# The product of the two convolved halves on GpSimd instead of VectorE, in the first pair of spans

## What was changed

For the 22 tiles of the first pair the product is issued on GpSimd, at the same place of the plan, with the same two waits. The two-column copies `head` of the next tile, for all pairs, move on GpSimd from behind `tail` (first unit after a tile) to the place of the low part (two units behind the product).

```diff
@@ VectorE
-                elif name == "product":
+                elif name == "product" and n >= FT:
                     product(n)
@@ GpSimd
+        def first_product(n):
+            w2 = 2 * WIDTH[0]
+            pool.wait_ge(ev("gelu_ready"), n + 1)
+            pool.wait_ge(ev("conv1"), n + 1)
+            pool.tensor_tensor(c[0][:, 0:w2], c[0][:, 0:w2], c[1][:, 0:w2], ALU.mult).then_inc(ev("hid_ready"), 1)
+
...
                 if name == "c12":
                     for s in (1, 0):
                         tail(n, s)
-                    if n + 1 < FT * PAIRS:
-                        for s in (0, 1):
-                            head(n + 1, s)
+                if name == "product" and n < FT:
+                    first_product(n)
+                if name == "low" and n + 1 < FT * PAIRS:
+                    for s in (0, 1):
+                        head(n + 1, s)
```

## The program it belongs to

```python
u = xn @ w_up                      # 1024 -> 2 * 2816
c = b_conv
for tap in range(3):
    c = c + w_conv[tap] * ext[:, tap:tap + S]      # ext: earlier rows, then u
a, g = jnp.split(c, 2, axis=-1)
h = gelu(a) * g                    # the product that the change is about
y = h @ w_down
```

## Baseline

| | us |
|---|---|
| median of the timed runs | 2861.37 |
| the profiled execution / its span | 2858.3 / 2856.5 |
| busy over the span: TensorE, VectorE, ScalarE, GpSimd | 2764.0, 1747.3, 1323.3, 431.2 |
| first pair (1350 to 1898, 548.0 long, with the end of the mixer's output): TensorE, VectorE, ScalarE, GpSimd busy | 525.17, 423.23, 314.80, 53.19 |
| second pair (1898 to 2380, 482.0 long): the same | 475.14, 249.46, 217.77, 45.78 |
| two neighbouring product groups on TensorE, undisturbed (start 1600.08, then 1602.01) | about 1.92 apart |
| VectorE in the first pair: product L2831, x22, mean | 0.883 |
| VectorE in the first pair: weight subtraction L2719 128x512, x215, mean | 0.700 |
| GpSimd L2989, sum of squares over 348 columns, x42, median | 0.934 |

### Profiler output for the unedited kernel

The page is one execution under the profiler, slowest core; times in us unless marked ns, Lnnn a source line. Parts: engine busy times, 40 slices in busy tenths (PEclk is TensorE's granted clock), DMA queues, the critical chain, the costliest instruction groups (busy, mean ns, idle before and its releaser), DMA issues. The chain is left out here.

```text
span 2856.5 us, 47085 instructions
## 1 busy us (share of the span) xinstructions
PE 2764.0 (97%) x17306; PEld 2646.6 (93%) x17306; DVE 1747.3 (61%) x2752; ACT 1323.3 (46%) x2520; POOL 431.2 (15%) x663
## 2 busy tenths in 40 slices
PE   8999999999999999999989999999999999999997
PEld 8888799989998989999989999999999998999997
DVE  5212167676767668877887777856544456445554
ACT  4212235454555445555655444773443366333442
POOL 2111021211112222222200000020000003001112
PEclk9999999999999999999999999999999999999998
DMA  5534266556655458777676666767665566755654
GB/s 186 195 128 144 89 206 189 187 161 217 215 165 162 134 201 254 258 265 259 219 281 208 211 212 221 252 204 250 203 200 172 188 204 198 244 185 188 205 194 120
DMA packets 373684, 569.44 MB, mean 199 GB/s; under 512 B 50578, under 2 KB 197586, under 8 KB 373458
## 3 DMA queue, kind: packets, MB, share of 16 engines
q1 hardware_dynamic: 371346, 566.31, 60.3%
q10 hardware_dynamic: 2112, 0.13, 0.0%
HBM read 415.33 MB, written 152.02 MB: 199 GB/s over the span
## 5 line engine op out<-in xcount | busy, mean ns | idle before, releaser
L2376 PE MATMUL f_ps<-f_xt,f_wh 128*128 128x348 f32 (+1 forms) x3696 | 670.6, 324 | 18.8 <-DVE both_high L2805 12.0
L2376 PEld LDWEIGHTS f_ps<-f_xt,f_wh 128*128 128x128 f32 x3696 | 604.9, 190 | 25.0 <-DVE both_high L2805 16.7
L2719 DVE TENSOR_TENSOR f_wl<-both_high,f_wh 128x512 fp32r<-128x512 f32 (+1 forms) x494 | 357.1, 736 | 203.8 <-ACT f_wh L2469 200.1
L2469 ACT ACTIVATE f_wh<-both_high 128x512 fp32r<-128x512 f32 (+1 forms) x494 | 298.8, 621 | 339.6 <-PE f_ps L2381 265.2
L2376 PE MATMUL f_ps<-f_gbuf,f_wh 128*128 128x348 f32 (+1 forms) x2112 | 383.6, 322 | 14.3 <-ACT f_ps L2582 6.3
L2381 PE MATMUL f_ps<-f_xt,f_wl 128*128 128x348 f32 (+1 forms) x1848 | 371.0, 323 | 0.0
L2376 PEld LDWEIGHTS f_ps<-f_gbuf,f_wh 128*128 128x128 f32 x2112 | 342.5, 188 | 19.9 <-ACT both_low L2587 10.0
L2381 PEld LDWEIGHTS f_ps<-f_xt,f_wl 128*128 128x128 f32 x1848 | 309.3, 189 | 0.0
L829 PE MATMUL pp<-gxh,gwh 128*128 128x416 f32 x792 | 290.9, 367 | 1.5 <-DVE gxl L778 1.3
L829 PE MATMUL pp<-gxh,gwl 128*128 128x416 f32 x792 | 279.4, 353 | 0.0
L829 PE MATMUL pp<-gxl,gwh 128*128 128x416 f32 x792 | 278.1, 351 | 0.0
(11 more groups left out here) (342 smaller groups left out, 4441.8 us busy)
## 6 DMA issues: line engine op xcount, KB each, us to landing
both_high<-in_w_up SPq DMA_DIRECT2D x220, 256.0 KB, 4.2
f_wh<-up_parts SPq DMA_DIRECT2D x176, 256.0 KB, 2.7
f_wl<-up_parts SPq DMA_DIRECT2D x176, 256.0 KB, 3.0
both_low<-in_w_gate SPq DMA_DIRECT2D x80, 512.0 KB, 4.6
up_parts<-f_wh SPq DMA_DIRECT2D x88, 256.0 KB, 2.9
up_parts<-f_wl SPq DMA_DIRECT2D x88, 256.0 KB, 3.4
both_high<-in_w_br SPq DMA_DIRECT2D x40, 512.0 KB, 4.7
both_high<-in_w_out SPq DMA_DIRECT2D x40, 512.0 KB, 4.5
```

The lines of the kernel that those rows point to most:

```text
L2376: pe.matmul(out, cut(wh, k), x(k), start=(start and k == 0 and x is xhi), stop=False, skip_group_check=not start or not stop)
L2469: act.activation(ring_slot(wh, e, w), src, ACT.Copy).then_inc(ev("w_hi"), 1)
L2719: dve.tensor_tensor(ring_slot(wl, e, w), src, ring_slot(wh, e, w).bitcast(F32), ALU.subtract).then_inc(ev("w_lo"), 1)
```

## Forecast, written ahead of the run

TensorE was taken to bound the kernel. Some 2.5 us won in the tiles, against 0 to 2 us more waiting at down-projections and nothing for the copies, led to 2859.5 us as likeliest, range 2852 to 2868.

## Timing with the edit

New time over old: 1.0019, so close to no change.

The kernel after takes 2866.01 us (median of 20 runs, 2861.01 to 2870.12), the kernel before, run beside it, 2861.58 us (20 runs, 2857.22 to 2864.65): a ratio of 1.0019, 95% interval 1.0013 to 1.0025. It is slower: by 4.4 us between the medians, by about 5.4 us by the ratio. The two profiled executions lie further apart, by 8.7 us; they are one execution of each kernel.

What follows compares the result with a forecast made beforehand.

Steps and rivals of the forecast that it cites:

- The tile's own gain: Up-projection tiles, first pair: about 0.36 us lost per tile, perhaps 0.15 us won back, 17 x 0.15 = 2.5 us.
- The wait beside GpSimd: VectorE operations with two SBUF operands stop during GpSimd's product: 0.88 us a tile given up, 0.9 to 1.1 us waiting returned.
- the start of the down-projections: First pair: the product's result arrives some 0.7 us later; waits, 2.7 us today, may grow 0 to 2 us over five starts.
- The rival forecast: Full VectorE holds off GpSimd; ScalarE 2 to 3 us late, TensorE loses 0.5 us a tile, near 2870 us; slower: 0.27.
- The copies that moved with the change: The two-column copies moved to a later place on GpSimd: claimed to cost nothing.
- the 6 us that the tiles offer: Seventeen of 22 first-pair tiles directly follow another; 17 x 0.36 = 6 us is the most that can be won.

## Looking back

### Why the prediction was wrong

The prediction was 2859.5 us, a little faster, with 2852 to 2868 as its range and 0.48 on no difference above 0.2%. The kernel got slower, by a ratio of 1.0019 (1.0013 to 1.0025): the time lies in the range, on the other side of the kernel before. That it came so near is luck: two terms were too small and partly cancelled. The tiles won 6.5 us where 2.5 were forecast, and the five stretches with a down-projection took 12.5 us more where 0 to 2 were; 5.9 of these are the clock.

**The main cause is TensorE's clock.** At the first four down-projections of the first pair TensorE stops for the low part of `h`, the operand that VectorE forms last. The stops went from 1.88, 1.25, 1.46 and 1.06 us to 1.84, 2.61, 2.71 and 2.30 us, and behind each of the four the granted clock fell from 1.00 to about 0.55, half speed, for one group of matmuls. These four groups took 14.51 us in place of 8.59, and the whole pair 495.76 in place of 489.77. With eight matmuls of no use put into each stop of the changed kernel the clock stayed at 1.00, and the time was level with the kernel before, a ratio of 0.9995 (0.9987 to 1.0004); in the kernel before the same matmuls moved nothing, 0.9999 (0.9991 to 1.0008). The Trainium skill ("TensorE: Matmul & The Clock Gate", "Part 1: The HAM clock gate") says that the array's clock is throttled by default, at 1.2 GHz, and that activity releases the throttle, to 2.4 GHz; the two levels agree with these rows, 0.54 to 0.56 and 1.00.

The profiles are single executions, and in each the clock also falls at other places (in the kernel before it is 0.66 over 1432 to 1442). All timed runs together say the same: the mean granted clock was 0.9884 over the 20 runs of the changed kernel and 0.9904 over 33 runs of the kernel before, made beside the experiments. Taken over a span of some 2860 us, that is 33.2 and 27.5 us lost to a clock below full (an estimate from these means), 5.7 us more, about the whole slowdown. With the extra matmuls the mean was 0.9907.

**The tile's own gain was real, and larger than forecast.** The prediction saw that the product on VectorE held up `c22`, the subtraction before the seventh product, and that this cost TensorE 0.36 us a tile; it expected 0.15 us of that back. TensorE's groups around it now follow at 1.92 us without a stop. In the second run of tiles the three steps from `c22` to `c22` were 14.84 + 13.80 + 12.94 = 41.58 us before and 13.97 + 14.04 + 12.38 = 40.39 after, 1.19 us less; over all 17 such steps of the first pair they were 242.8 and 236.3, 6.5 us less. That is the whole 0.36 us a tile, where 2.5 us were forecast.

**The wait beside GpSimd was right in size.** The prediction charged 0.9 to 1.1 us of waiting a tile against 0.88 us of relief. The subtraction beside the product took 1.77 us in place of 0.69, so 1.08 us, in 16 of the 22 tiles; over the pair VectorE lost 19.4 us of products and got some 17 us of longer subtractions (218 of them, 0.778 us in place of 0.700). With the product cut to two columns the subtraction was back at 0.69 us. The Trainium skill ("SBUF — State Buffer", "Who interferes with whom") states that a VectorE instruction with two SBUF inputs contends with a GpSimd instruction that reads SBUF. It also states that a VectorE instruction with at most one SBUF input, outside the 2-port modes, does not contend with GpSimd. This trace agrees on both: 1.77 us with two operands in SBUF, 0.51 us for `c22` with one in PSUM.

**The step that failed is the start of the down-projections.** The prediction had its waits at 2.7 us and let them grow by 0 to 2 us over five starts. It read only the wait that the trace named, 2.7 us in two stops, and let two more pass that were marked as issue time; all four were 5.65 us. They grew by 3.8 us, and the fifth by another 0.95. At the second to fourth, where the growth lies, TensorE came 0.84 to 0.92 us earlier, counted from the same point of its work, and the low part of `h` came 0.32 to 0.46 us later. It waits there for a down weight that is still being loaded and split, with VectorE idle for 1.55 us ahead of the split at the second, so the time that TensorE won in the run came back as a longer stop. That nearly cancels: without the 5.9 us at half the clock the pair would be 489.8 us long, as before, and the changed kernel with its clock held is level with the one before. What made it slower was priced nowhere in the prediction: one stop of some 2 us can cost another 1.4 to 1.6 us at half the clock.

**The rival forecast did not happen.** It had GpSimd held off for 5 us by a full VectorE, and ScalarE late behind it. All 22 products took 1.67 to 1.71 us; where VectorE's subtraction of a weight ran beside one, it began after the product and was the one that waited. ScalarE waited 1.28 us for one of them, without TensorE waiting in the run. The copies that moved with the change cost nothing that could be measured, as forecast: moved alone they gave 1.0004 (0.9995 to 1.0012).

What stays open is why the low part of `h` does not come earlier with the tiles. With the product cut to two columns the four stops were 6.96 us in all, against 9.46 with the whole product and 5.65 before, so about two thirds of the growth went with GpSimd's long product, in single executions. Two of the stops were still 2.51 and 2.03 us, and the gain was 2.5 us and not the 6 us that the tiles offer. The loads of the down weights end the waits in that chain, but a run that loads them earlier was not made.

### What to carry to other kernels

Work that is taken off a busy engine pays only if what ends the stage moves too: here the tiles got quicker and the next stage still waited for weights on their way, so what the tiles won came back as a longer stop behind them. Look at how long each single stop of TensorE is, and at the granted clock behind it, before and after, and not only at the sum of idle time. Moving an elementwise operation with SBUF operands from a full VectorE to GpSimd returns little where VectorE's next operations read two SBUF operands: 19.4 us left and some 17 us came back.

### What the runs showed that was not expected

The clock can fall after stops as short as 1.84 us, and the stop alone does not decide it: it fell behind 1.84 us in the kernel after and behind 2.01 and 2.03 us in two variants (the moved copies alone, and GpSimd's product cut to two columns), and did not behind 1.88 us in the kernel before, behind 2.02 us with the moved copies alone, or behind 2.51 us with two columns. A fall cost 1.4 to 1.6 us in the kernel after, and eight unneeded matmuls in the stop prevented it in all four places.
